# Two attention mixers of a hybrid decoder block: each as one program, with 256-column projection chunks and a merged instruction order

## The chip, the cores and the metric

The kernel runs on one NeuronCore of a Trainium2 chip. The metric is device time in microseconds (us) of one execution. TensorE (PE in the profile, PEld for its weight loads), VectorE (DVE), ScalarE (ACT), GpSimd (POOL) and SyncE (SP, here the queue that starts most transfers) each work through their own instructions in program order and meet at semaphores.

## The reference, cut to what matters

A first block (short convolution, sparse attention, gated delta rule, mixture of experts) is followed by four layers. Each layer is a mixer and a SwiGLU feed-forward; the change touches the mixers of the second and the fourth layer, on 256 tokens of width 1024 in float32.

```python
def swa_mixer(h, positions, w_in, sinks, w_out):        # second layer
    proj = h @ w_in                                     # 1024 -> 1280
    # 16 query heads of 64, 2 key and 2 value heads
    q = partial_rope(q); k = partial_rope(k)            # first 16 of the 64 numbers are rotated
    s = q k^T * 64**-0.5                                # only 0 <= qpos - kpos < B_WINDOW
    mx = max(max(s), sink); p = exp(s - mx)
    p = p / (sum(p) + exp(sink - mx))
    return (p v) @ w_out

def diff_mixer(h, positions, lam_init, w_in, lam_vec, norm_w, w_out):   # fourth layer
    proj = h @ w_in                                     # 1024 -> 3072
    # 8 heads with two 64-wide query and key maps each, values of 128
    p = softmax(causal(q k^T * 64**-0.5))
    a = p[:, :, 0] - lam * p[:, :, 1]
    out = head_rms_norm(a v, norm_w) * (1 - lam_init)
    return out @ w_out
```

## The kernel before, in words

The whole block is one program. Weights come through `Stream` (lines 455 to 532): pieces of 1 MB land in four raw buffers (`send`, on SP), ACT rounds a piece to its high part (`lift`, line 511), DVE subtracts to get its low part (`lower`, line 521), and PE multiplies three products of high and low parts (`product`, lines 548 to 551). Three pieces may be held as high and low parts; a piece is lifted once the piece three before it has been used.

`windowed` (lines 484 to 514) and `differential` (lines 757 to 794) are both written as a row of separate stages, each a `Block` of its own, so that no engine starts a stage before all have ended the one before:

- `project` (lines 681 to 780): PE multiplies the hidden state, two tiles of 128 tokens, with chunks of 512 columns (two pieces of four deep each); ACT copies the first token tile of a finished chunk out of PSUM, DVE the second (line 424). ACT lifts and DVE lowers the coming pieces beside that.
- `rotate` (lines 467 to 481): six DVE instructions over all heads. `windowed` then makes its band mask on POOL and copies its keys twice; `differential` computes `lam` in three small stages.
- `transpose_in` (lines 164 to 187), for queries and keys: PE turns 128x128 squares, ACT copies them out with the scale.
- `attention` (lines 226 to 371): 8 units of four heads (or maps) and one token tile. A unit is scored on PE, gets its mask added, its row maximum found and subtracted on DVE (lines 324 to 331), is raised by ACT (line 305), summed and inverted by DVE (lines 341 to 349), turned by PE (line 295), copied by ACT (line 311), multiplied with the values on PE (line 276) and stored by DVE (lines 358 and 360).
- `differential` ends with `rms_rows` (lines 190 to 223): five DVE passes over all of `y` and one POOL power.

`layer_tail` (lines 863 to 1227) follows: it turns `y` (line 967), multiplies with the output weights and does the feed-forward. Other mixers (`mlstm`, `hgrn`, and the sparse attention of the first block, whose exponentials with a row sum stand in line 2856) are already single programs in which `weave` (lines 554 to 564) merges generators of each engine: each generator yields a mark ahead of a group of instructions, and on each engine the group with the lowest mark is issued next. The marks fix the order; only semaphores decide when an instruction starts.

Of the kernel before, what the change touches and what calls it, by code (L numbers as in the profile page):

```python
# [161 lines left out]


def transpose_in(k, name, src, dst, n_tiles=8, scale=None, src_cols=None,
                 factor=1.0):

    nc, T, ps = k.nc, k.T, k.ps
    cols = src_cols or (lambda t, i: src[:, t, i * P:(i + 1) * P])
    with Stage(nc, name) as st:
        turned, copied = st.sem("turned"), st.sem("copied")  # L170
        block = st.block()

        @block.tensor
        def _(pe):
            for i in range(n_tiles):
                if i >= 8:
                    pe.wait_ge(copied, i - 7)
                for t in range(k.NT):
                    last = pe.transpose(ps[:, i % 8, t * P:(t + 1) * P], cols(t, i), k.ident[:])
                last.then_inc(turned, 1)  # L180

        @block.scalar
        def _(act):
            for i in range(n_tiles):
                act.wait_ge(turned, i + 1)
                act.activation(dst[:, i, :], ps[:, i % 8, :T], ACT.Copy if scale is None else ACT.Identity,
                               scale=factor if scale is None else scale[:, i:i + 1]).then_inc(copied, 1)


def rms_rows(k, name, src, dst, gain=None, groups=1, mean=True, factor=1.0, sq=None):  # L190


    nc, NT = k.nc, k.NT
    d = src.shape[2] // groups
    shape = [P, NT, groups, d]
    with Stage(nc, name) as st:
        sq = st.sb("sq", shape) if sq is None else sq
        ss = st.sb("ss", [P, NT, groups])
        step, summed, rooted = st.sem("step"), st.sem("summed"), st.sem("rooted")
        block = st.block()  # L200
        v = src.rearrange("p t (g d) -> p t g d", g=groups)
        w = dst.rearrange("p t (g d) -> p t g d", g=groups)
        sf = ss[:].rearrange("p t g -> p (t g)")
        c = 1.0 / d if mean else 1.0

        @block.vector
        def _(dve):
            after = Chain(dve, step)
            after(dve.tensor_tensor(sq[:], v, v, ALU.mult))
            after(dve.tensor_reduce(ss[:], sq[:], AX.X, ALU.add))  # L210

            dve.tensor_scalar(ss[:], ss[:], c / factor ** 2, 1e-6 / factor ** 2, ALU.mult, ALU.add
                              ).then_inc(summed, 1)
            dve.wait_ge(rooted, 1)
            op = dve.tensor_tensor(w, v, ss[:].unsqueeze(3).to_broadcast(shape), ALU.mult)
            if gain is not None:
                after(op)
                dve.tensor_tensor(w, w, gain.unsqueeze(1).unsqueeze(1).to_broadcast(shape), ALU.mult)

        @block.gpsimd  # L220
        def _(pool):
            pool.wait_ge(summed, 1)
            pool.tensor_tensor(sf, sf, k.nhalf[:, :NT * groups], ALU.pow).then_inc(rooted, 1)


def attention(k, name, units, q_of, k_of, v_of, bias_of, out_of, dv, sink_of=None, minus=None,
              keys=None):

    nc, ps = k.nc, k.ps
    G = len(units[0][0])
    keys = keys or (lambda t: list(range(t + 1)))
    NK = max(len(keys(t)) for _, t in units) * P
    O = G // 2 if minus else G
    with Stage(nc, name) as st:
        S = st.sb("S", [P, 2, G, NK])
        PT = st.sb("PT", [P, 2, O, NK])  # L240
        mx = st.sb("mx", [P, 2, G])
        sm = st.sb("sm", [P, 2, G])
        es = st.sb("es", [P, 2, G])
        step = st.sem("step")
        scored, biased, shifted, raised = st.sem("scored"), st.sem("biased"), st.sem("shifted"), st.sem("raised")
        mixed, turned, turned_out = st.sem("mixed"), st.sem("turned"), st.sem("turned_out")
        applied, stored, sunk = st.sem("applied"), st.sem("stored"), st.sem("sunk")
        block = st.block()


        sc = lambda u: ps[:, 2 * (u % 2):2 * (u % 2) + 2, :].rearrange("p b (g n) -> p g b n", n=256)
        pairs = lambda ap: ap.rearrange("p (g b) n -> p g b n", b=2)
        tr = ps[:, 4:6, :].rearrange("p b (g n) -> p (b g) n", n=256)
        ob = lambda u: ps[:, 6 + u % 2, :O * dv].rearrange("p (g n) -> p g n", n=dv)

        @block.tensor
        def _(pe):
            def scores(u):
                heads, t = units[u]
                if u >= 2:  # L260
                    pe.wait_ge(biased, u - 1)
                for g, h in enumerate(heads):
                    for i, kt in enumerate(keys(t)):
                        last = pe.matmul(sc(u)[:, g // 2, g % 2, i * P:(i + 1) * P], q_of(h, t), k_of(h, kt),
                                         start=True, stop=True)
                last.then_inc(scored, 1)

            def apply(u):
                heads, t = units[u]
                pe.wait_ge(turned_out, u + 1)  # L270
                if u >= 2:
                    pe.wait_ge(stored, u - 1)
                for g in range(O):
                    h = heads[2 * g] if minus else heads[g]
                    for i, kt in enumerate(keys(t)):
                        last = pe.matmul(ob(u)[:, g, :], PT[:, u % 2, g, i * P:(i + 1) * P], v_of(h, kt),
                                         start=i == 0, stop=i == len(keys(t)) - 1)
                last.then_inc(applied, 1)

            for u in range(min(2, len(units))):  # L280
                scores(u)
            for u, (heads, t) in enumerate(units):
                if u + 2 < len(units):
                    scores(u + 2)
                if u >= 1:
                    apply(u - 1)
                if minus:
                    pe.wait_ge(mixed, u + 1)
                else:
                    pe.wait_ge(raised, u + 1)  # L290
                if u >= 1:
                    pe.wait_ge(turned_out, u)
                for g in range(O):
                    for i, kt in enumerate(keys(t)):
                        last = pe.transpose(tr[:, g, i * P:(i + 1) * P],
                                            S[:, u % 2, 2 * g if minus else g, i * P:(i + 1) * P], k.ident[:])
                last.then_inc(turned, 1)
            apply(len(units) - 1)

        @block.scalar  # L300
        def _(act):
            for u, (heads, t) in enumerate(units):
                n = len(keys(t)) * P
                act.wait_ge(shifted, u + 1)
                act.activation(S[:, u % 2, :, :n], S[:, u % 2, :, :n], ACT.Exp).then_inc(raised, 1)
                if sink_of:
                    act.activation(es[:, u % 2, :], es[:, u % 2, :], ACT.Exp).then_inc(sunk, 1)
                act.wait_ge(turned, u + 1)
                if u >= 2:
                    act.wait_ge(applied, u - 1)  # L310
                act.activation(PT[:, u % 2, :, :n], tr[:, :O, :n], ACT.Copy).then_inc(turned_out, 1)

        @block.vector
        def _(dve):
            after = Chain(dve, step)

            def shift(u):
                heads, t = units[u]
                n = len(keys(t)) * P
                s, m, b = S[:, u % 2, :, :n], mx[:, u % 2, :], u % 2  # L320
                dve.wait_ge(scored, u + 1)
                if u >= 2:
                    dve.wait_ge(turned, u - 1)
                dve.tensor_tensor(pairs(s), sc(u)[:, :G // 2, :, :n], pairs(bias_of(heads, t)), ALU.add
                                  ).then_inc(biased, 1)
                dve.wait_ge(biased, u + 1)
                after(dve.tensor_reduce(m, s, AX.X, ALU.max))
                if sink_of:
                    after(dve.tensor_tensor(m, m, sink_of(heads), ALU.max))
                    after(dve.tensor_tensor(es[:, b, :], sink_of(heads), m, ALU.subtract))  # L330
# [3536 lines left out]
```

## Time and profile before

| what | value |
|---|---|
| median of 3 runs | 2680.09 us (2677.89 to 2682.85) |
| the profiled execution | 2685.51 us, of which 2683.6 us span from first to last instruction |
| PE busy | 2358.8 us (88%) |
| DVE busy | 1879.7 us (70%) |
| ACT busy | 1147.8 us (43%) |
| mean granted TensorE clock | 0.904 |
| mean DMA rate | 213 GB/s |

Busy time counts the modelled length of each instruction; matmuls overlap in the array, so that the distance from start to start tells more about PE than the length of one. The granted clock is 1.00 at 2.4 GHz and 0.50 at 1.2 GHz. A wait is named by the instruction that ended last before it was released.

### The profile page before, as it was taken

Reading aid. Unit: us, or ns where it says so; the run is one execution under the profiler, and the core shown is the slowest. Engines: PE = TensorE matmul, PEld = TensorE weight load, DVE = VectorE, ACT = ScalarE, POOL = GpSimd, SP = SyncE. Lnnn points to the kernel's source line nnn. Section 1 sums busy time; section 2 is a strip of 40 time slices with the busy share of each in tenths; the row PEclk is TensorE's granted clock in tenths of the full one; section 3 lists DMA queues with packets and bytes.
Section 4 is the critical chain, followed back from the end, with each engine's and each line's share of the span. In section 5 each row is a group of like instructions: output and inputs, shape, how many; then the busy total and the mean of one; then the engine's idle time right before and its main releaser. Section 6 shows DMA issues by size and latency. Waiting matters only on the chain. (4 is left out here: it accounts for less than half of the span.)

```text
span 2683.6 us, 33070 instructions
## 1 busy us (share of the span) xinstructions
PE 2358.8 (88%) x13313; PEld 2058.2 (77%) x13313; DVE 1879.7 (70%) x2047; ACT 1147.8 (43%) x1133; POOL 138.5 (5%) x250
## 2 busy tenths in 40 slices
PE   7799688899999999797998779997787997955997
PEld 7788467788787878686997668996776996744996
DVE  5676676588888888556886658865676885565545
ACT  3343143377776777343432324433433442322432
POOL 3000100000000000000110001100000110000000
PEclk9889887899999999898998779998898997957999
DMA  7641743399999999345992257964317991404552
GB/s 245 204 135 49 239 150 110 105 358 367 356 366 357 365 356 363 130 142 190 357 358 99 79 173 248 368 215 134 110 41 228 378 346 45 174 0 141 192 185 78
DMA packets 405035, 572.69 MB, mean 213 GB/s; under 512 B 68752, under 2 KB 296592, under 8 KB 404880
## 3 DMA queue, kind: packets, MB, share of 16 engines
q1 hardware_dynamic: 380688, 482.44, 54.2%
q0 software_dynamic: 24192, 88.09, 8.9%
q8 instruction: 108, 1.77, 0.3%
q14 instruction: 47, 0.39, 0.0%
HBM read 569.39 MB, written 1.05 MB: 213 GB/s over the span
## 5 line engine op out<-in xcount | busy, mean ns | idle before, releaser
L521 DVE TENSOR_TENSOR st_lo<-st_raw,st_hi 128x2048 fp32r<-128x2048 f32 (+1 forms) x194 | 441.9, 2280 | 335.3 <-ACT st_hi L511 335.0
L511 ACT CAST st_hi<-st_raw 128x2048 fp32r<-128x2048 f32 (+1 forms) x194 | 367.6, 1898 | 481.0 <-PE ps L551 318.0
L549 PE MATMUL ps<-sb_h_hi,st_hi 128*128 128x256 f32 x1600 | 460.2, 288 | 24.9 <-PEq L61 16.5
L550 PE MATMUL ps<-sb_h_lo,st_hi 128*128 128x256 f32 x1600 | 459.0, 287 | 0.0
L551 PE MATMUL ps<-sb_h_hi,st_lo 128*128 128x256 f32 x1600 | 459.0, 287 | 0.0
L521 DVE TENSOR_TENSOR es_lo<-es_raw,es_hi 128x2048 fp32r<-128x2048 f32 x192 | 428.4, 2285 | 1.1 <-ACT es_hi L511 0.6
L511 ACT CAST es_hi<-es_raw 128x2048 fp32r<-128x2048 f32 x192 | 367.6, 1915 | 85.2 <-PE ps L551 66.9
L549 PEld LDWEIGHTS ps<-sb_h_hi,st_hi 128*128 128x128 f32 x1600 | 314.0, 196 | 28.4 <-issue 17.8
L550 PEld LDWEIGHTS ps<-sb_h_lo,st_hi 128*128 128x128 f32 x1600 | 313.9, 196 | 1.4
L551 PEld LDWEIGHTS ps<-sb_h_hi,st_lo 128*128 128x128 f32 x1600 | 313.5, 196 | 0.0
L549 PE MATMUL ps<-st_hi,sb_h_hi 128*128 128x512 f32 (+2 forms) x416 | 168.4, 405 | 56.4 <-DVE st_lo L521 35.6
L549 PE MATMUL ps<-es_hi,moe_hg_hi 128*128 128x512 f32 x512 | 211.1, 412 | 1.0 <-PEq L61 1.0
L550 PE MATMUL ps<-es_lo,moe_hg_hi 128*128 128x512 f32 x512 | 203.0, 396 | 0.0
L551 PE MATMUL ps<-es_hi,moe_hg_lo 128*128 128x512 f32 x512 | 202.6, 396 | 0.0
L511 ACT CAST hs_hi<-hs_raw 128x1024 fp32r<-128x1024 f32 (+2 forms) x86 | 86.4, 1010 | 194.0 <-PE ps L551 99.1
L521 DVE TENSOR_TENSOR hs_lo<-hs_raw,hs_hi 128x1024 fp32r<-128x1024 f32 (+2 forms) x86 | 100.5, 1176 | 98.1 <-ACT hs_hi L511 97.7
L551 PE MATMUL ps<-st_hi,sb_h_lo 128*128 128x512 f32 (+2 forms) x416 | 164.9, 396 | 0.0
L550 PE MATMUL ps<-st_lo,sb_h_hi 128*128 128x512 f32 (+2 forms) x416 | 164.8, 396 | 0.0
L1190 DVE SCALAR_TENSOR_TENSOR t_ada<-t_aw,c,t_ada 128x1024 f32<-128x1024 f32 x126 | 156.7, 1279 | 0.1
L549 PE MATMUL ps<-st_hi,t_hid_hi 128*128 128x512 f32 x352 | 143.0, 406 | 0.0
L549 PEld LDWEIGHTS ps<-st_hi,sb_h_hi 128*128 128x128 f32 x416 | 83.8, 202 | 75.5 <-DVE st_lo L521 37.2
L550 PE MATMUL ps<-st_lo,t_hid_hi 128*128 128x512 f32 x352 | 139.3, 396 | 0.0
(666 smaller groups left out, 4166.6 us busy)
## 6 DMA issues: line engine op xcount, KB each, us to landing
st_raw<-in_ffn_w_in_dram SPq DMA_DIRECT2D x88, 1024.0 KB, 9.3
t_aw<-in_ada_w_dram POOLq DMA_DIRECT2D x144, 512.0 KB, 7.1
es_raw<-in_w_expert_gate_dram SPq DMA_DIRECT2D x128, 512.0 KB, 6.5
es_raw<-in_w_expert_up_dram SPq DMA_DIRECT2D x128, 512.0 KB, 8.1
es_raw<-in_w_expert_down_dram SPq DMA_DIRECT2D x64, 1024.0 KB, 7.5
st_raw<-in_ffn_w_out_dram SPq DMA_DIRECT2D x44, 1024.0 KB, 7.0
hs_raw<-in_w_in_dram SPq DMA_DIRECT2D x36, 512.0 KB, 6.5
st_raw<-in_hgrn_w_in_dram SPq DMA_DIRECT2D x16, 1024.0 KB, 7.3
```

Of the source, the lines that this page charges most:

```text
L511: act.copy(p.at(self.hi[:, m % self.held, :]), p.at(self.raw[:, n % self.slots, :])).then_inc(self.high, 1)
L521: dve.tensor_tensor(p.at(self.lo[:, m % self.held, :]), p.at(self.raw[:, n % self.slots, :]), p.at(self.hi[:, m % self.held, :]).bitcast(F ...
L549: pe.matmul(out, a_hi, b_hi, start=start, stop=False, skip_group_check=True)
L550: pe.matmul(out, a_hi, b_lo, start=False, stop=False, skip_group_check=True)
L551: return pe.matmul(out, a_lo, b_hi, start=False, stop=stop, skip_group_check=True)
L1190: op = dve.scalar_tensor_tensor(at, aw[:, m % 4, :], k.c[:, kb:kb + 1], at, ALU.mult, ALU.add)
```

## The change

`transpose_in`, `rms_rows`, `attention`, `rotate` and the small helper stages are taken out. A class `WovenHeads` holds one mixer as generators per engine, and `windowed` and `differential` give it their heads, marks and extra steps. The plan of the weights changes too: all pieces of the two projections are 256 columns wide and eight deep, in the order keys and values, then queries (`windowed`, 5 chunks), or keys, queries, values for two heads at a time (`differential`, 12 chunks). The amount of weights is the same.

Per chunk `c` (marks 10c): PE multiplies token tile 0 at 10c and token tile 1 at 10c+5. ACT at 10(c+1) waits for the chunk, copies both tiles out, and lifts the piece three ahead of the copied chunk. DVE at 10(c+1) lowers that piece, and at 10(c+1)+1 rotates the heads of chunk c. PE at 10(c+1)+4.9 turns the rotated chunk; ACT at 10(c+1)+7 copies it. Units are smaller: 512 numbers a row (two heads by 256 keys, or four by 128) in `windowed`, 256 or 512 in `differential`, twelve and sixteen units. The mask and the maximum stay on DVE; subtraction and row sum move into ACT's exponential, one per head. `differential` mixes its two maps with one factor, and its norm is done for two heads at a time (squares with a row sum on ACT, power on POOL, one DVE pass with the gain).

```diff
-        project(k, "wa_in", tokens_to(k, U), also=[(sinks[:], rows(A["swa_sinks_2"][0]))])
-        rotate(k, "wa_rope", U[:, :, 0:1152], 18, cos, sin, tmp)
...
-        attention(k, "wa_a", [(list(range(h, h + 4)), t) for t in range(NT) for h in range(0, H, 4)],
...
+    def pe_chunks(self, pe):
+        for c in range(self.end - self.first):
+            yield 10 * c
+            wh, wl = S.take(pe)
+            if c >= 2:
+                pe.wait_ge(self.drained, c - 1)
+            for t in range(2):
+                if t:
+                    yield 10 * c + 5
+                for kt in range(8):
+                    last = product(pe, k.ps[:, c % 2, t * HB:(t + 1) * HB], ...)
+            last.then_inc(S.used, 1)
+    def pe_preps(self, pe):
+        for n, (c, cols, dst, scale) in enumerate(self.preps):
+            yield 10 * (c + 1) + 4.9
+            pe.wait_ge(self.roped, n + 1)
+            if n >= 1:
+                pe.wait_ge(self.placed, n)
...
+    def pe_scores(self, pe):
+        for i, (t, maps, need) in enumerate(self.units):
+            yield self.at[i]
+            pe.wait_ge(self.placed, need)
...
+    def act_chunks(self, act):
+        for c in range(N + 1):
+            yield 10 * c
+            if c:
+                act.wait_ge(S.used, self.first + c)
+                act.copy(self.U[:, :, (c - 1) * HB:c * HB], ...).then_inc(self.drained, 1)
+            if c < N:
+                S.lift(act, self.first + c + S.held)
+    def act_preps(self, act):
+            yield 10 * (c + 1) + 7
+    def act_raises(self, act):
+            yield self.at[i] + 1.5
+            for j in range(n):
+                last = act.activation(s[:, j, :w], s[:, j, :w], ACT.Exp, bias=self.mx[:, i % 4, j:j + 1],
+                                      accum_out=self.sm[:, i % 4, j:j + 1])
+    def dve_chunks(self, dve):
+            yield 10 * c
+            S.lower(dve, self.first + c + S.held)
+    def dve_ropes(self, dve, cos, sin):
+            yield 10 * (c + 1) + 1
+            dve.wait_ge(self.drained, c + 1)
...
+    def dve_biases(self, dve):
+            yield self.at[i] + 1
+    def dve_mixes(self, dve):
+            yield self.turn_at[u] - 0.5
+    def dve_stores(self, dve):
+            yield self.turn_at[u] + self.lag + 1
...
+            c = b // 4 + 1                                   # windowed, b = 0 and 8
+            at += [10 * c + 19.9, 10 * c + 19.92, 10 * c + 29.9, 10 * c + 29.92, 10 * c + 34.9, 10 * c + 34.92]
+        turn_at = [a + 5 + 2.5 * (i % 2) for i, a in enumerate(at)]
...
+                at += [30 * g + 29.9 + 10 * t, 30 * g + 29.92 + 10 * t]      # differential, g = 0 to 3
+                turn_at.append(30 * g + 40.05 + 10 * t)
+        def act_squares(act):
+                yield turn_at[u] + w.lag + 1.5
+                act.wait_ge(w.stored, u + 1)
...
+        @block.tensor
+        def _(pe):
+            weave(w.pe_chunks(pe), w.pe_preps(pe), w.pe_scores(pe), w.pe_turns(pe), w.pe_applies(pe))
```

The lag between turns and products is 3 in `windowed` and 5 in `differential`.

## Rows read from the trace of the kernel before

**Rows 1.** Stretches: busy PE, PEld, DVE, ACT, POOL (instructions), then PEclk, DMA, GB/s

```profile
1484.00:1514.50 30.50, 30.41 (x144) 25.69 (x144) 15.00 (x9) 12.78 (x9) 0.00 (x0) 0.91 0.50 173
...
1525.60:1571.50 45.90, 37.57 (x240) 33.45 (x240) 37.89 (x72) 15.16 (x25) 0.00 (x0) 0.67 0.00 1
...
2275.00:2342.50 67.50, 66.98 (x288) 54.99 (x288) 33.19 (x19) 27.81 (x19) 0.00 (x0) 0.98 0.55 190
...
2361.00:2427.00 66.00, 31.54 (x162) 24.86 (x158) 48.95 (x73) 9.89 (x16) 0.00 (x0) 0.58 0.00 0
```

**Rows 2.** Timeline: first matmuls of the mixers, and first of the tails

```profile
1483.96 0.76 PE L549 MATMUL ps<-st_hi,sb_h_hi 128*128 128x512 f32 x1 [9.85 <-PEq L61]
...
1571.60 0.66 PE L967 MATMUL ps<-ident,sb_y 128*128 128x128 f32 x2 [0.85 <-PEq L61]
...
2275.10 0.76 PE L549 MATMUL ps<-st_hi,sb_h_hi 128*128 128x512 f32 x1 [9.84 <-PEq L61]
...
2438.75 0.66 PE L967 MATMUL ps<-ident,sb_y 128*128 128x128 f32 x2 [13.54 <-PEq L61]
```

**Rows 3.** Timeline: first and last of 48 matmuls of 256 columns

```profile
1508.50 0.28 PE L549 MATMUL ps<-st_hi,sb_h_hi 128*128 128x256 f32 x1
...
1514.13 0.28 PE L551 MATMUL ps<-st_hi,sb_h_lo 128*128 128x256 f32 x1
```

**Rows 4.** Groups of instructions in the fourth mixer, 2275 to 2440 us, shapes apart

```profile
L521 DVE TENSOR_TENSOR st_lo<-st_raw,st_hi 128x2048 fp32r<-128x2048 f32 x13 | 29.8, 2292 | 33.6 <-ACT st_hi L511 33.6
L511 ACT CAST st_hi<-st_raw 128x2048 fp32r<-128x2048 f32 x13 | 24.8, 1909 | 43.0 <-PE ps L551 28.6 <-DMA st_raw<-in_diff_w_in_dram 7.7 <-PEq L61 6.7
...
L424 ACT COPY df_U<-ps 128x512 f32<-128x512 f32 x6 | 3.5, 582 | 0.8 <-PE ps L551 0.8
...
L324 DVE TENSOR_TENSOR df_a_S<-ps,sb_causal 128x512 f32<-128x512 f32 x4 | 2.8, 689 | 12.3 <-PE ps L264 10.5 <-PE ps L295 1.7
...
L349 DVE SCALAR_TENSOR_TENSOR df_a_S<-df_a_S,df_lam 128x128 f32<-128x128 f32 x8 | 2.5, 349 | 0.1
L311 ACT ACTIVATE df_a_PT<-ps 128x512 f32<-128x512 f32 x4 | 2.4, 597 | 29.0 <-PE ps L295 29.0
...
L3777 ACT ACT_TABLE_LOAD x1 | 1.3, 1283 | 8.5 <-PEq L61 8.5
...
L3773 DVE TENSOR_TENSOR df_pr<-df_lv 128x64 f32<-128x64 f32 x1 | 0.2, 226 | 0.3 <-PEq L61 0.3
```

**Rows 5.** Exponentials with a row sum in the sparse attention, groups, whole span

```profile
L2856 ACT ACTIVATE ns_sc<-ns_sc,ns_mx 128x256 f32<-128x256 f32 x16 | 8.0, 500 | 16.2 <-DVE ns_mx L2989 16.2
L2856 ACT ACTIVATE ns_sc<-ns_sc,ns_mx 128x128 f32<-128x128 f32 x16 | 6.3, 394 | 16.4 <-DVE ns_mx L2989 16.4
L2856 ACT ACTIVATION_READ_ACCUMULATOR ns_sc<-ns_sc,ns_mx 128x1 f32 x32 | 6.0, 187 | 0.0
```

**Rows 6.** Timeline: ACT's first lifts that wait for landing, second and fourth mixer

```profile
1490.11 1.91 ACT L511 CAST st_hi<-st_raw 128x2048 fp32r<-128x2048 f32 x1 [4.22 <-DMA st_raw<-in_swa_w_in_dram]
...
2283.08 1.91 ACT L511 CAST st_hi<-st_raw 128x2048 fp32r<-128x2048 f32 x1 [6.06 <-DMA st_raw<-in_diff_w_in_dram]
```

**Rows 7.** Stretches of the third mixer, already merged by marks (columns as in rows 1)

```profile
1915.00:1921.00 6.00, 6.00 (x25) 5.49 (x26) 0.00 (x0) 2.31 (x2) 0.00 (x0) 0.60 0.00 0
...
1927.00:1933.00 6.00, 4.57 (x28) 4.57 (x29) 3.67 (x3) 3.81 (x4) 0.00 (x0) 0.75 0.25 96
1933.00:1939.00 6.00, 6.00 (x22) 5.00 (x22) 4.83 (x5) 1.92 (x1) 0.00 (x0) 0.68 0.48 175
1945.00:1951.00 6.00, 6.00 (x33) 4.91 (x31) 6.00 (x6) 2.78 (x2) 0.00 (x0) 1.00 0.50 175
```

**Rows 8.** Timeline of PE there: the matmul that ended a wait

```profile
1928.43 0.77 PE L3722 MATMUL ps<-hg_QF 128*128 128x64 f32 x5 [3.73 <-DVE hg_QF L3622]
```

**Rows 9.** Timeline: PE's turns of four squares, and the next group, second mixer

```profile
1541.90 0.61 PE L295 MATMUL ps<-ident,wa_a_S 128*128 128x128 f32 x4
1542.44 1.26 PE L264 MATMUL ps<-wa_kT,wa_qT 64*128 64x128 f32 x16
```

More of the change, by code:

```diff
@@ L161, in ahead @@
     return weights
[L164 to L187, printed above, removed]
@@ L190, in rms_rows @@
[L190 to L223, printed above, removed]
@@ L226, in attention @@
[L226 to L330, printed above, removed]
-                dve.tensor_tensor(s, s, m.unsqueeze(2).to_broadcast([P, G, n]), ALU.subtract
-                                  ).then_inc(shifted, 1)
-            def finish(u):
-                heads, t = units[u]
-                n = len(keys(t)) * P
-                s, l = S[:, u % 2, :, :n], sm[:, u % 2, :]
-                dve.wait_ge(raised, u + 1)
-                if u >= 2:
-                    dve.wait_ge(stored, u - 1)
-                after(dve.tensor_reduce(l, s, AX.X, ALU.add))
-                if sink_of:
-                    dve.wait_ge(sunk, u + 1)
-                    after(dve.tensor_tensor(l, l, es[:, u % 2, :], ALU.add))
-                after(dve.reciprocal(l, l))
-                if minus:
-                    after(dve.tensor_tensor(s, s, l.unsqueeze(2).to_broadcast([P, G, n]), ALU.mult))
-                    for g in range(O):
-                        last = dve.scalar_tensor_tensor(S[:, u % 2, 2 * g, :n], S[:, u % 2, 2 * g + 1, :n],
-                                                        minus(g), S[:, u % 2, 2 * g, :n], ALU.mult, ALU.add)
-                    last.then_inc(mixed, 1)
-            def store(u):
-                heads, t = units[u]
-                dve.wait_ge(applied, u + 1)
-                out = out_of(heads, t)
-                if minus:
-                    dve.tensor_copy(out, ob(u)).then_inc(stored, 1)
-                else:
-                    dve.tensor_tensor(out, ob(u), sm[:, u % 2, :].unsqueeze(2).to_broadcast([P, G, dv]),
-                                      ALU.mult).then_inc(stored, 1)
-            shift(0)
-            for u in range(len(units)):
-                if u + 1 < len(units):
-                    shift(u + 1)
-                if u >= 1:
-                    store(u - 1)
-                finish(u)
-            store(len(units) - 1)
@@ L3766, in differential @@
         pr, lam = sb("pr", [P, 2, D]), sb("lam", [P, 2])
[L3767 to L3772 removed]
+        qT, kT = sb("qT", [P, 8, T]), sb("kT", [P, 8, T])
+        sq, ss = sb("sq", [P, NT, 1024]), sb("ss", [P, 4, NT, 2])
@@ new lines, in differential @@
+        small, lam_step, dotted, opened = st.sem("small"), st.sem("lam_step"), st.sem("dotted"), st.sem("opened")
+        squared, spread, rooted, norm_step = st.sem("squared"), st.sem("spread"), st.sem("rooted"), st.sem("norm_step")
+        half = lambda h: slice((h % 2) * D, (h % 2 + 1) * D)
+        preps = []
+        for g in range(4):
+            for j, (dst, scale) in enumerate(((kT, 1.0), (qT, D ** -0.5))):
+                c = 3 * g + j
+                preps.append((c, lambda t, i, c=c: U[:, t, c * HB + i * P:c * HB + (i + 1) * P],
+                              dst[:, 2 * g:2 * g + 2, :], scale))
@@ new lines, in differential @@
+        units, turns, at, turn_at = [], [], [], []
+        for g in range(4):
+            for t in range(NT):
+                turns.append((t, (2 * g, 2 * g + 1), (len(units), len(units) + 1), 3 * g + 2))
+                units += [(t, (4 * g + s, 4 * g + 2 + s), 2 * g + 2) for s in range(2)]
+                at += [30 * g + 29.9 + 10 * t, 30 * g + 29.92 + 10 * t]
+                turn_at.append(30 * g + 40.05 + 10 * t)
+        w = WovenHeads(k, st, "df_in", U, preps, [(4, None)] * 8, units, turns, at, turn_at, 5,
+                       q_of=lambda m, t: qT[half(m), m // 2, t * P:(t + 1) * P],
+                       k_of=lambda m, n: kT[half(m), m // 2, :n],
+                       v_of=lambda h, kt: U[:, kt, (3 * (h // 2) + 2) * HB + h % 2 * P:(3 * (h // 2) + 2) * HB + (h % 2 + 1) * P],
+                       mask=lambda t, n: k.causal[:, t, :n],
+                       out_of=lambda t, hs: y[:, t, hs[0] * P:(hs[-1] + 1) * P].rearrange("p (h d) -> p h d", d=P),
+                       dv=P, lam=lam[:, 0:1])
@@ new lines, in differential, with _, act_lam @@
+        block = st.block()
+        done = lambda g: turn_at[2 * g + 1] + w.lag + 1
+        @block.sync
+        def _(sp):
+            sp.dma_start(lv[:], A["diff_lambda_2"][0].partition_broadcast(P)).then_inc(small, 16)
+            sp.dma_start(gain[:], rows(A["diff_norm_2"][0])).then_inc(small, 16)
+            S.send(sp, w.end + S.held - 1)
+        def act_lam(act):
+            yield 7
+            act.wait_ge(dotted, 1)
+            act.activation(lam[:], lam[:], ACT.Exp).then_inc(opened, 1)
@@ new lines, in act_squares, with dve_lam @@
+        def act_squares(act):
+            for u, (t, outs, of, v) in enumerate(turns):
+                yield turn_at[u] + w.lag + 1.5
+                act.wait_ge(w.stored, u + 1)
+                for j, h in enumerate(outs):
+                    last = act.activation(sq[:, t, h * P:(h + 1) * P], y[:, t, h * P:(h + 1) * P], ACT.Square,
+                                          accum_out=ss[:, h // 2, t, h % 2:h % 2 + 1])
+                last.then_inc(squared, 1)
+        def dve_lam(dve):
+            after = Chain(dve, lam_step)
+            yield 5
+            dve.wait_ge(small, 32)
@@ L3794, in differential, with dve_norms @@
-        rms_rows(k, "df_n", y[:], y[:], gain[:], groups=H, factor=1.0 - lam_init)
+        def dve_norms(dve):
+            for g in range(4):
+                yield done(g) + 3
+                dve.wait_ge(squared, 2 * g + 2)
+                dve.tensor_scalar(ss[:, g], ss[:, g], 1.0 / (P * keep ** 2), 1e-6 / keep ** 2, ALU.mult, ALU.add
+                                  ).then_inc(spread, 1)
+                yield done(g) + 8
+                dve.wait_ge(rooted, g + 1)
+                for t in range(NT):
+                    for h in (2 * g, 2 * g + 1):
+                        at_h = y[:, t, h * P:(h + 1) * P]
+                        dve.scalar_tensor_tensor(at_h, at_h, ss[:, g, t, h % 2:h % 2 + 1], gain[:], ALU.mult, ALU.mult)
```

289 lines of the change are left out of this document (209 added, 80 removed).

## The prediction

> **What bounds the kernel now.** I read the stretches first, then the timeline's ends, then the groups by shape. The second mixer runs from 1483.96 to 1571.60, 87.6 us, the fourth from 2275.10 to 2438.75, 163.7 us [rows 2]. Both begin with a stretch in which PE works all the time, ACT and DVE less than half of it, and the clock is nearly full (30.5 us at 0.91, 67.5 us at 0.98); both end in an attention of 45.9 and 66 us in which PE has real work for less than half of the time and the clock is at 0.67 and 0.58 [rows 1]. There DVE is the longest, with units that wait for each other's small steps. The reader should see two regimes one behind the other. PE is not idle for want of weights, except that ACT waits once at each start for a landing [rows 6].
>
> **The change, part by part.** *Removed:* the whole of the serial stretches, the two-tile copies on DVE, the subtraction and row sum of the softmax, and the last norm over all of `y`. *Added:* smaller instructions. *Moved:* the attention into the projection. What it is worth is set by whether PE, in its new program order, finds its data in time. So I walk the order of the marks with durations of rows.
>
> Prices. A matmul of 256 columns starts every (1514.13 - 1508.50)/47 = 0.12 us [rows 3], so half a chunk (24) takes 2.85 us and a chunk 5.7. Turning a square takes (1542.44 - 1541.90)/4 = 0.135 us [rows 9]; I take that for every 128 columns of scores and products. ACT's copy of a chunk takes 0.58 and a lift 1.91, together 2.5; a lower takes DVE 2.3 [rows 4]. A mask or a maximum over 512 numbers takes 0.69 [rows 4], so a unit's pass with negation and gaps takes 1.65 us, or 1.8 with the sinks; with 256 numbers, about 1.1 (between the 0.23 of 64 numbers and that 0.69 [rows 4]). The rotation of one chunk has 64 numbers an instruction, no row has exactly that: by the 0.23 of 64 numbers [rows 4], six with partial overlap and one dependent step give 1.15; the bounds are 0.9 and 1.4. Two exponentials with row sums take 2 x (0.39 + 0.19), less an overlap, 1.0, or 1.2 at 256 numbers [rows 5]; two squares with a row sum have no row, I take 1.0 too (nearest row the same form), with bounds of 0.8 and 1.2. A copy of 512 numbers takes ACT 0.6 [rows 4]. A store takes 0.45 (the same two rows of DVE). The new program ends and starts two stages instead of some fifteen; that is within what is counted below.
>
> *The loop that decides.* PE turns chunk c between the halves of chunk c+1, and nothing behind that turn can pass it. The turn waits for the rotation; on DVE the rotation stands behind the lower of the piece three ahead; that lower waits for ACT's lift, and the lift stands behind ACT's copy of chunk c. So from the end of chunk c to its turn there are 2.5 + 2.3 + 1.15 = 5.95 us, and PE has a half chunk, 2.85 us, to do meanwhile. PE waits at each rotated chunk, where before it never waited between chunks [rows 1].
>
> *Fourth mixer, one group of three chunks (keys, queries, values of two heads), from ACT's copy of the turned queries on:*
> - ACT copies out the values and lifts, 2.5; DVE lowers, 2.3, and passes over the two units of tile 0, 2.2; ACT raises the second, 1.0: 8.0. (PE's chunk of keys, 5.7, lies beside.)
> - ACT copies out the keys and lifts, 2.5; lower 2.3; two passes over tile 1, 3.3; rotation 1.15: 9.25.
> - PE turns the keys, 0.6, second half of the queries, 2.85, products of tile 0, 0.5; DVE stores, 0.45; ACT squares, 1.0, and, behind that in its order, copies the turned keys, 0.6: 6.0.
> - ACT copies out the queries and lifts, 2.5; lower 2.3; rotation 1.15: 5.95.
> - PE turns the queries, 0.6, second half of the values, 2.85, products, 0.7; store 0.45, squares 1.0, copy of the queries 0.6: 6.2.
>
> Sum 35.4 us at full clock. PE's own work in it is 3 x 5.7 + 32 x 0.135 = 21.4, so that PE waits 14 us, in pieces of about 6.5, 4.7 and 2 to 3. Group 0 has no attention beside it: PE's first chunk, ACT held until about 10 by the landing [rows 6] and its lift, the table load of 1.28 [rows 4] and `lam`, two loops, 33 in all. After the last group its attention stands alone: passes 5.5, raise 1.1, mix 1.3, turn, copy and products 2.5 at half clock, store, squares, norm on three engines 4.5 (four passes of 0.35 in it [rows 4]), and waits between, 17. At full clock: 33 + 3 x 35.4 + 17 = 156, against 163.7: -7.5.
>
> *Second mixer:* chunk 0 at half clock at first (0.09 of 30.5 us is missing [rows 1], 5.5 us at half), 8.3; chunk 1 with the copies of keys 10; chunk 2 one loop and a half, 9.4; chunks 3 and 4 have two passes (3.6) between lower and rotation, 13.5 and, with turns, copies and scores behind each other, 15.9. That is 57 at the last chunk. Half of the units are still to come, since their queries come last: six passes, 10.8, one rotation, 1.15, mixes and stores, 4, two waits of DVE for scores, 4.5, and the chain of the last two units, 7.5: 28. Sum 85 against 87.6: -2.6.
>
> *The clock.* In the third mixer, merged in the same way, a wait of PE of 3.73 us [rows 8] was followed by stretches at 0.75 and 0.68, that is (0.25 + 0.32) x 6 / 0.5 = 6.8 us at half speed, and behind another wait a stretch stood at 0.60, 4.8 us at half; where PE was busy throughout, 1.00 [rows 7]. Half speed behind a wait hits just the half chunk that is on the path: a loss between 0 and 2.85 us; I take 2.4, half of 4.8. There are eight waits above 3 us in the fourth mixer, 19, and 2 more for the shorter ones, and four in the second, 9.6. So the sum becomes -10 + 21 + 9.6 = **+21 us**: fourth mixer 177.5, second 94.5. The Trainium skill ("TensorE: Matmul & The Clock Gate", section "HAM oscillation — how this bites in real kernels") says that a loop whose waits are long enough throttles PE again in every pass; it speaks against this change, and [rows 7] agree. Without that, the sum would be the -10.
>
> *Other edits.* The same 1 MB pieces now land in rows of 1 KB rather than 2 KB; only the landing at each start is uncovered [rows 6], worth 0 to 2 us each; I take 0, as ACT waits there only once. The output weights are still fetched two pieces ahead, so the wait for them in the tail stays as it is. POOL's masks and powers lie beside other work.
>
> Against the profiled execution: 2685.5 + 21 = 2706.5. That execution is 5.4 us above the median, so I forecast 2701 for the median.
>
> **Rivals.**
> 1. *PE is the bound.* If rotations come in time, the mixers last as long as PE's work: second 28.5 + 164 x 0.135 + 2.7 of half clock + 8 of tail = 61, fourth 4 x 21.4 + 17 + 1.3 = 104; 86 us less, 2594. For it: PE is only half used in the attention [rows 1]. It decides where the loop of 5.95 us falls under the 2.85 us of half a chunk; the lift and lower in front of the rotation alone take 4.2 [rows 4], so I give it 0.08. "Perfetto Trace Analysis" of the Trainium skill, section "Optimization Strategy", says that regimes with different busiest engines may gain by being interleaved; rows 1 show such regimes, but the rule does not see the order in which one engine must wait.
> 2. *The loop as said, but the clock stays up.* Then -10: 2670. It needs that waits of 4 to 6 us cost no clock, against [rows 7] and for the 0.98 of an unbroken projection [rows 1]. 0.20.
> 3. *The loop at half clock throughout.* If PE has no unbroken stretch in which the clock comes back, each group loses the rest of both half chunks and some 4 us of the key chunk, 5 us more, 15 in all, the second mixer 6 and the ends 4: 2726. 0.10.
> 4. *Nothing much:* gains and losses within 5 us, between forecast and rival 2; 0.12.
>
> **How the numbers follow.** The forecast has 0.50, rival 1 has 0.08, 2 has 0.20, 3 has 0.10, 4 has 0.12. Anything within 0.2% (5.4 us) can't be told from no change. Faster: rivals 1 and 2, 0.28; same 0.12; slower 0.60. The range takes in rival 2 with a few us of the rotation's and squares' bounds (12 rotations and 8 pairs of squares, 3 to 4 us each way) and above the forecast the worst clock of nearly every wait: 2664 to 2725. It leaves out rival 1 and the upper part of rival 3. The forecast's own range is 2690 to 2715.
>
> **What would show it.** Right: matmuls of the turned chunk wait for DVE's rotation 3 to 6 us at a time, some eight plus four times; DVE waits for ACT's lift; the granted clock in the merged mixers falls to about 0.75; the fourth lasts 170 to 185 us, the second 90 to 98. Wrong: PE without waits over 1 us inside the mixers (rival 1), a clock above 0.9 beside long waits (rival 2), or the time going to landings.

## The result, and the profile after

The changed kernel takes 2695.53 us (median of five runs, 2691.39 to 2698.78), the kernel before 2679.78 in the same comparison. The ratio is 1.0055, interval 1.0040 to 1.0069: slower by 15.75 us, where +21 was forecast. The profiled execution took 2691.48 us, with a span of 2689.7.

The first view is the timeline around the ends of the two mixers in the changed kernel: the first lift of each, which starts within 0.03 us of its first matmul, and the first turn of the stage behind it (the answers to [rows 2]).

```profile
1480.09 1.90 ACT L268 CAST st_hi<-st_raw 128x2048 fp32r<-128x2048 f32 x1 [6.68 <-PEq L61]
1580.19 1.08 PE L724 MATMUL ps<-ident,sb_y 128*128 128x128 f32 x4 [0.78 <-PEq L61]
2281.14 1.90 ACT L268 CAST st_hi<-st_raw 128x2048 fp32r<-128x2048 f32 x1 [6.67 <-PEq L61]
2445.96 1.30 PE L724 MATMUL ps<-ident,sb_y 128*128 128x128 f32 x5 [3.95 <-PEq L61]
```

The second mixer lasts 100.1 us instead of 87.6, the fourth 164.8 instead of 163.7. By these spans nearly all of the loss lies in the shorter mixer, and the longer one, for all its new order, gained nothing. The stretches of the changed kernel answer to [rows 1]:

```profile
core 0: us, PE busy (x) PEld busy (x) DVE busy (x) ACT busy (x) POOL busy (x), PEclk, DMA share, GB/s
1480.00:1510.00 30.00, 23.67 (x149) 23.29 (x150) 11.29 (x18) 9.88 (x8) 2.80 (x2) 0.79 0.53 176
...
1530.00:1550.00 20.00, 16.41 (x91) 14.16 (x89) 10.78 (x34) 8.75 (x32) 0.00 (x0) 0.74 0.00 0
1550.00:1580.20 30.20, 25.84 (x125) 23.06 (x123) 11.75 (x41) 11.52 (x39) 0.00 (x0) 0.57 0.01 1
...
2313.00:2348.00 35.00, 25.74 (x187) 24.52 (x187) 16.03 (x36) 13.05 (x30) 0.00 (x0) 0.89 0.32 104
2348.00:2383.00 35.00, 24.33 (x181) 23.05 (x181) 17.61 (x42) 13.99 (x34) 1.01 (x1) 0.88 0.20 68
2383.00:2418.00 35.00, 25.58 (x181) 24.30 (x179) 16.46 (x36) 13.99 (x34) 1.01 (x1) 0.85 0.00 1
2418.00:2446.00 28.00, 13.70 (x71) 11.59 (x72) 11.89 (x40) 7.83 (x32) 2.01 (x2) 0.68 0.00 1
```

The serial regimes are gone: every stretch has work on PE, DVE and ACT. But no engine fills its stretch, and the clock, 0.98 in the projection before [rows 1], is now 0.85 to 0.89 in the fourth mixer's groups and 0.57 in the last 30 us of the second. Taken over the whole of each mixer, the views of stretches show what the change did to PE, first for the kernel before, then for the changed one:

```profile
1483.96:1571.60 87.64, 72.31 (x405) 62.91 (x405) 56.16 (x89) 31.67 (x44) 0.75 (x2) 0.75 0.17 61
2275.10:2438.75 163.65, 106.96 (x488) 87.57 (x489) 95.52 (x107) 45.33 (x53) 2.91 (x1) 0.74 0.23 79
```

```profile
1480.06:1580.19 100.13, 81.11 (x468) 74.54 (x469) 42.16 (x110) 39.97 (x93) 2.80 (x2) 0.74 0.16 53
2281.12:2445.96 164.84, 109.69 (x744) 103.39 (x745) 73.73 (x174) 59.89 (x139) 4.04 (x4) 0.82 0.24 78
```

PE stood idle for 72.0 us in the two mixers before and for 74.2 after: its idle time did not go, it got another cause. It was busy for 11.5 us more, with more and smaller matmuls and in part at half clock. The mean clock of a whole mixer did not fall in the fourth (0.82 against 0.74); what fell is the clock beside the projection.

What PE waits for stands in the timeline at its turns of a rotated chunk (in brackets: us that PE stood idle, and who released it):

```profile
1494.70 0.66 PE L3288 MATMUL ps<-ident,wa_KD 128*128 128x128 f32 x4 [3.29 <-DVE wa_KD L3401]
1505.58 0.66 PE L3288 MATMUL ps<-ident,wa_U 128*128 128x128 f32 x4 [2.99 <-DVE wa_U L3397]
1519.51 0.84 PE L3288 MATMUL ps<-ident,wa_U 128*128 128x128 f32 x4 [4.79 <-DVE wa_U L3397]
1534.87 1.12 PE L3288 MATMUL ps<-ident,wa_U 128*128 128x128 f32 x4 [3.59 <-DVE wa_U L3397]
...
2300.01 1.12 PE L3288 MATMUL ps<-ident,df_U 128*128 128x128 f32 x4 [8.56 <-DVE df_U L3397]
2311.53 0.97 PE L3288 MATMUL ps<-ident,df_U 128*128 128x128 f32 x4 [2.94 <-DVE df_U L3397]
2332.84 1.12 PE L3288 MATMUL ps<-ident,df_U 128*128 128x128 f32 x4 [5.30 <-DVE df_U L3397]
2345.32 0.66 PE L3288 MATMUL ps<-ident,df_U 128*128 128x128 f32 x4 [3.95 <-DVE df_U L3397]
```

The other two groups repeat the last two lines. All twelve waits together are 14.7 + 38.6 = 53.3 us. Why the wait of 5.30 is so long is seen on ACT and DVE just before it:

```profile
2324.11 0.56 ACT L3341 COPY df_U<-ps 128x512 f32<-128x512 f32 x1
2324.58 1.91 ACT L268 CAST st_hi<-st_raw 128x2048 fp32r<-128x2048 f32 x1
2326.52 2.29 DVE L278 TENSOR_TENSOR st_lo<-st_raw,st_hi 128x2048 fp32r<-128x2048 f32 x1 [1.20 <-ACT st_hi L268]
2328.73 0.68 DVE L3415 TENSOR_TENSOR df_sc<-ps,sb_causal 128x512 f32<-128x512 f32 x1
...
2331.76 0.22 DVE L3392 TENSOR_TENSOR df_tmp<-df_U,sb_cos 128x64 f32<-128x64 f32 x1
2332.57 0.22 DVE L3397 TENSOR_TENSOR df_U<-df_tmp 128x64 f32<-128x64 f32 x1
```

ACT has the chunk out at 2324.67. The rotation needs nothing else, and takes 1.0 us, but it stands on DVE behind the lower, which stands behind the lift, and then behind two passes over scores (2328.73 to 2331.8): PE turns at 2332.84, 8.7 us after the copy began. Before, a rotation ran once for the whole mixer, with no lower near it (`rotate`, lines 3467 to 3481 of the kernel before; `windowed` stands there from line 3484 and `differential` from line 3757).

### The profile page after: what moved, and what is told of

The parts are those of the page before. It is cut to its first block and busy times, and to the rows that moved or that the text cites. A ratio compares the mean times of both kernels' runs of the same rounds, so it can differ in the third digit from the quotient of the medians.

```text
span 2689.7 us, 33824 instructions
## 1 busy us (share of the span) xinstructions
PE 2370.0 (88%) x13633; PEld 2085.5 (78%) x13633; DVE 1843.8 (69%) x2135; ACT 1170.0 (43%) x1268; POOL 140.0 (5%) x253
## 5 line engine op out<-in xcount | busy, mean ns | idle before, releaser
L306 PE MATMUL ps<-st_hi,sb_h_hi 128*128 128x256 f32 (+2 forms) x544 | 202.9, 373 | 51.9 <-DVE st_lo L278 31.1
L307 PE MATMUL ps<-st_lo,sb_h_hi 128*128 128x256 f32 (+2 forms) x544 | 196.9, 362 | 0.0
L308 PE MATMUL ps<-st_hi,sb_h_lo 128*128 128x256 f32 (+2 forms) x544 | 195.5, 359 | 0.0
L306 PEld LDWEIGHTS ps<-st_hi,sb_h_hi 128*128 128x128 f32 x544 | 119.2, 219 | 67.8 <-DVE st_lo L278 32.7
L278 DVE TENSOR_TENSOR hs_lo<-hs_raw,hs_hi 128x1024 fp32r<-128x1024 f32 (+2 forms) x86 | 100.3, 1175 | 92.6 <-ACT hs_hi L268 92.1
```

Source lines behind the costliest of these rows:

```text
L278: dve.tensor_tensor(p.at(self.lo[:, m % self.held, :]), p.at(self.raw[:, n % self.slots, :]), p.at(self.hi[:, m % self.held, :]).bitcast(F ...
L306: pe.matmul(out, a_hi, b_hi, start=start, stop=False, skip_group_check=True)
L307: pe.matmul(out, a_hi, b_lo, start=False, stop=False, skip_group_check=True)
L308: return pe.matmul(out, a_lo, b_hi, start=False, stop=stop, skip_group_check=True)
```

## The experiments

Times are medians; each ratio is to the kernel before, run on the same chip in the same comparison (2682.3 us for the first four runs, 2683.1 for the last four). On the theory the loop by which PE waits for a rotation that is queued behind lift, lower and passes makes the time, and the clock adds to it.

### One mixer at a time

The first run weaves only the second mixer, the other only the fourth; the mixer that is left is that of the kernel before. The edit is the plan's line and the function, here for the first:

```diff
-           [("df_in", [p for g in range(0, 1024, HB) for c in (1024, 0, 2048) for p in columns(df, 8, c + g, c + g + HB)])]]
+           [("df_in", columns(A["diff_w_in_2"][0], 8, 0, 3072))]]
```

> Only the second mixer is woven; the fourth is that of the kernel before. Theory (both woven mixers lose by the wait of PE for the rotation, the second more, since six units are left behind its last chunk): the second mixer takes about 100 us instead of 87.6, so the kernel takes about 2680 + 12 = 2692, a ratio to the kernel before of 1.003 to 1.006. Rival (the time that the change costs is spread over the kernel and not made in the mixers): no more than half of the +15.75, ratio below 1.003.

> Only the fourth mixer is woven; the second is that of the kernel before. Theory: the fourth lasts 165 us, as in the changed kernel's profile, against 163.7 before, so the kernel takes 2680 + 1 to 4, ratio 1.000 to 1.0015. The forecast as it was written (177.5 us, by half clock behind each of eight waits) would give +14, ratio 1.005. If the second mixer's change is harmless and the fourth holds the loss: +12 or more.

The second alone takes 2694.87 us, ratio 1.0046 (1.0029 to 1.0063), and its mixer 100.4 us. The fourth alone takes 2690.07, ratio 1.0028 (1.0017 to 1.0039), and its mixer 165.0. So the second mixer holds more of the loss, as the spans say; in its run the mixer, 12.8 us longer than before, accounts for all of the 12.5 us of the medians. The fourth's ratio is above what was expected of it: its span is longer by 1.3 us than before, and the runs by 7.7. The two ratios add up to 0.0074, which with their intervals agrees with the 0.0055 of both. Where the other 6 us of that run lie is left open. In its profile 1.4 us more than before lie between the mixers and 1.8 behind the fourth; in the changed kernel's profile the same parts are 2.6 and 1.1 shorter than before.

### The rotation ahead of the lower

```diff
     def dve_ropes(self, dve, cos, sin):
...
-            yield 10 * (c + 1) + 1
+            yield 10 * (c + 1) - 0.5
```

> On VectorE, in both woven mixers, the rotation of a chunk stands ahead of the lower of the piece three ahead and ahead of the passes beside it, instead of behind them. Loop theory: from the end of a chunk to its turn there are then ACT's copy 0.58 and the rotation 1.0, together 1.6 us, less than the 2.85 us of half a chunk, so the matmuls of the turned chunk wait 0 to 1 us instead of 3 to 8.6, twelve times; a group of the fourth mixer falls from 36.5 us to between 24 and 29, the fourth mixer to 120 to 140, the second to 80 to 88; the kernel takes 2640 to 2670, under both the changed kernel (2695.5) and the one before (2679.8). Rival (ACT's lift and DVE's lower are the pace of the weights, and the wait for the rotation only shows it): PE then waits for the lower of its weights instead, and the kernel stays within 5 us of the changed one.

It takes 2636.81 us, ratio 0.9838 (0.9821 to 0.9855): 58 us less than the changed kernel by the two ratios, for one number, and faster than both. The second mixer lasts 79.2 us, the fourth 128.1; the time and the second mixer lie a little under the ranges expected. The timeline of this run at PE's turns has only these two with a wait above 1 us, one at the start of each mixer:

```profile
1494.72 0.66 PE L3288 MATMUL ps<-ident,wa_KD 128*128 128x128 f32 x4 [2.04 <-DVE wa_KD L3401]
...
2276.49 0.66 PE L3288 MATMUL ps<-ident,df_U 128*128 128x128 f32 x4 [3.54 <-DVE df_U L3397]
```

So 53.3 us of these waits became 5.6, and no wait for a lower took their place: the rival falls. The mixers gained 57.7. Their stretches, as shown above for the changed kernel, are in this run:

```profile
1482.36:1561.56 79.20, 66.66 (x468) 61.52 (x469) 42.09 (x110) 39.27 (x93) 2.80 (x2) 0.89 0.20 67
2261.57:2389.64 128.07, 101.75 (x745) 95.74 (x745) 73.61 (x174) 59.82 (x139) 4.04 (x4) 0.87 0.31 101
```

PE stood idle for 38.9 us instead of 74.2: of the 47.7 us of waits that went, 12.4 came back as others, the largest for mixed maps (12.0 us in the fourth mixer, 5.8 in the changed kernel). And PE was busy for 22.4 us less (14.4 in the second mixer, 8.0 in the fourth) with the same matmuls. That part is the clock, which at 0.89 and 0.87 is not at its best here either, as stretches of this run show:

```profile
1532.00:1562.00 30.00, 23.12 (x151) 19.98 (x150) 14.22 (x48) 14.34 (x47) 0.00 (x0) 0.87 0.00 1
...
2316.00:2342.00 26.00, 22.57 (x186) 21.57 (x186) 17.36 (x41) 13.13 (x31) 1.02 (x1) 1.00 0.25 82
```

As many matmuls as a group of the fourth mixer has (186) fit into 26 us at full clock. From keys to keys the groups take 28.7 and 26.8 us, where they took 36.2 and 36.8 at 0.85 to 0.89. And the second mixer's tail ran mostly at full clock, at 0.5 in the changed kernel. The same steps of the tail stand here in the timelines of the changed kernel, then of this run:

```profile
1560.58 1.97 PE L3329 MATMUL ps<-wa_U,wa_PT 128*128 128x64 f32 x8
1562.47 2.07 PE L3299 MATMUL ps<-wa_kT,wa_qT 64*128 64x128 f32 x8
1564.48 1.11 PE L3316 MATMUL ps<-ident,wa_sc 128*128 128x128 f32 x4
```

```profile
1545.20 1.16 PE L3299 MATMUL ps<-wa_kT,wa_qT 64*128 64x128 f32 x8
1547.12 0.66 PE L3316 MATMUL ps<-ident,wa_sc 128*128 128x128 f32 x4 [0.77 <-ACT wa_sc L3360]
...
1549.74 1.00 PE L3329 MATMUL ps<-wa_U,wa_PT 128*128 128x64 f32 x8
```

At half clock a unit costs PE 2.07 + 1.11 + 1.97 = 5.15 us, at full 2.8. From the end of the last chunk to the stage behind, the changed kernel takes 1580.2 - 1545.2 = 35.0 us, this run 1561.6 - 1531.4 = 30.2; PE is busy for 30.7 and 23.3 us of that.

### Work in the wait, to keep the clock

```diff
     def pe_preps(self, pe):
...
-            pe.wait_ge(self.roped, n + 1)
             if n >= 1:
                 pe.wait_ge(self.placed, n)
+            for i in range(24):
+                pe.matmul(k.ps[:, 2, :k.T], k.h_hi[:, i % 8, :P], k.h_hi[:, i % 8, :], start=True, stop=True)
+            pe.wait_ge(self.roped, n + 1)
```

> Ahead of each of the twelve waits for the rotation, PE does 24 matmuls of 256 columns whose result nobody reads (2.9 us at full clock; the bank is overwritten by the turned chunk right behind). Theory that half clock behind each wait is what the waiting costs beside the wait itself, 2.4 us each, as forecast: the clock in the fourth mixer's groups rises from 0.87 to above 0.95, and the kernel gains 15 to 29 us against the changed one, about 2670 to 2680. Theory that this term was over-sized: the kernel stays within 6 us of 2695, and where a wait was shorter than the filler (the fifth chunk of the second mixer had none) it costs up to 3 us each.

It takes 2680.90 us, ratio 0.9989 (0.9979 to 1.0000), 18 us less than the changed kernel by the ratios. The rotation comes no sooner; PE only does useless work until then. Yet the loss is gone: the fourth mixer lasts 156.7 us (8.1 less), the second 93.1 (7.0 less). The timeline of this run at the turn that was 5.30 late, and the stretch around it:

```profile
2325.84 3.11 PE L3286 MATMUL ps<-sb_h_hi 128*128 128x256 f32 x24
2331.39 0.66 PE L3290 MATMUL ps<-ident,df_U 128*128 128x128 f32 x4 [2.43 <-DVE df_U L3399]
```

```profile
2313.00:2345.00 32.00, 28.49 (x224) 27.33 (x224) 16.05 (x36) 12.93 (x29) 0.00 (x0) 0.95 0.28 93
```

3.11 us of filler and 2.43 of rest are the old wait; the clock of the stretch is 0.95 instead of 0.89. In the second mixer the filler ahead of the last turn, where PE had not waited, took 5.3 us; if all of that lay on the path, the mixer would stand at about 88 without it. So half clock behind the waits costs about 8 us in the fourth mixer and, by that estimate, 12 in the second. PE's busy time gave the same another way: 8.0 and 14.4 us. The gain lies in the range of the first theory, near its low end, but it is shared out otherwise than forecast (21 and 9.6).

### One link of the loop

```diff
-            yield 10 * (c + 1) + 1
+            yield 10 * (c + 1) + 0.5
```

> As the changed kernel, but DVE rotates a chunk directly behind the lower, ahead of the two passes over scores that stood between them (keys of three groups in the fourth mixer, 3.3 us; two chunks of the second, 2 to 3.6 us). Loop theory with every link in it (lift, lower, passes): the waits for the rotated keys of groups 1 to 3 fall from 5.1 to about 1.8 to 2.5, the fourth mixer from 164.8 to 152 to 157, the second from 100 to 94 to 98; all other waits stay, so the kernel gains 10 to 18 us of the 58 that the rotation ahead of both gave: 2677 to 2686. Rival (the passes are the whole of it, lift and lower are covered): it gains 40 or more, about 2645. Rival (only lift and lower count): under 4 us.

It takes 2672.57 us, ratio 0.9961 (0.9948 to 0.9974); mixers 92.1 and 153.9 us. In this run's timeline a group begins with these turns (keys, queries, keys of the next):

```profile
2320.59 0.66 PE L3288 MATMUL ps<-ident,df_U 128*128 128x128 f32 x4 [2.27 <-DVE df_U L3397]
2331.82 0.66 PE L3288 MATMUL ps<-ident,df_U 128*128 128x128 f32 x4 [3.96 <-DVE df_U L3397]
...
2352.50 0.66 PE L3288 MATMUL ps<-ident,df_U 128*128 128x128 f32 x4 [1.95 <-DVE df_U L3397]
```

The keys wait 2.0 to 2.3 us instead of 5.1, less by the two passes; the queries wait 3.95 as before, since no pass stood ahead of them. Both links count: of the 57.7 us that the rotation ahead of everything took off the two mixers, 18.9 come with the passes alone, the other 39 once lift and lower go too; both rivals fall. The gain, 19 us by the spans and 25 by the ratios, is above the range that was expected, which counted the waits alone: PE stood idle for 12.2 us less in the two mixers and was busy for 6.7 less. Where the clock came back is less clear, as it stood at 0.95 from 2320 to 2352 but at 0.85 in the group behind.

### More matmuls ahead of the turn

Here DVE keeps the changed kernel's order, and PE gets a whole chunk to do instead of a half.

```diff
     def pe_preps(self, pe):
...
-            yield 10 * (c + 1) + 4.9
+            yield 10 * (c + 1) + 9.85
...
     def act_preps(self, act):
...
-            yield 10 * (c + 1) + 7
+            yield 10 * (c + 1) + 9.95
```

> As the changed kernel (DVE's order unchanged), but PE turns a chunk behind the whole next chunk instead of between its halves, and ACT copies it out just ahead of that chunk's own copy. Loop theory: 5.95 us of loop stand against 5.7 us of matmuls instead of 2.85, 9.25 for the keys; the waits for rotated queries fall from 4 to under 1 us, those for keys from 5.1 to about 3; but scores then follow at once and wait 1 to 2 us for the copy. The fourth mixer about 140 to 152, the second 86 to 96, the kernel 2665 to 2685. Rival (the wait only shows another bound, so that what PE does meanwhile is of no account): within 5 us of 2695.

It takes 2640.12 us, ratio 0.9840 (0.9818 to 0.9862); mixers 91.8 and 122.9 us. The loop is as long as before, yet by the ratios the time is 58 us less than the changed kernel's: what counts is the loop against PE's work beside it. In this run's timeline, the keys of a group, the scores behind the queries, the next keys, and the group's stretch:

```profile
2315.51 0.66 PE L3288 MATMUL ps<-ident,df_U 128*128 128x128 f32 x4 [1.71 <-DVE df_U L3397]
2324.96 0.79 PE L3299 MATMUL ps<-df_kT,df_qT 64*128 64x128 f32 x8 [1.28 <-ACT df_qT L3350]
2341.05 0.66 PE L3288 MATMUL ps<-ident,df_U 128*128 128x128 f32 x4 [1.68 <-DVE df_U L3397]
```

```profile
2315.00:2341.00 26.00, 22.58 (x186) 21.54 (x186) 17.95 (x46) 14.55 (x37) 1.01 (x1) 1.00 0.41 129
```

It did better than expected. PE had more beside the loop of the keys than the 5.7 us of a chunk (scores and products too), which may be why; and waits of 1.3 and 1.7 us left the clock at 1.00 here. The second mixer gained less: its waits for rotations fell from 14.7 to 1.1 us, but the mixer by only 8.3, since other waits came in (3.1 and 1.1 us for exponentials, four of 0.7 for turned chunks) and its clock stayed at 0.74.

### What is late next

Two more edits on top of the rotation in front. The mixing of two maps is put ahead of the rotation that waits for a chunk's end, and then ACT's squares behind its copy of the turned chunk:

```diff
     def dve_mixes(self, dve):
...
-            yield self.turn_at[u] - 0.5
+            yield self.turn_at[u] - 0.6
```

```diff
         def act_squares(act):
...
-                yield turn_at[u] + w.lag + 1.5
+                yield turn_at[u] + w.lag + 2.2
```

> Rotation ahead of lower, and the mixing of two maps ahead of the rotation that is due beside it. In the version with the rotation alone in front, PE waits 2.55 to 2.95 us three times for the mixed map of tile 1, since the mixing stands on DVE behind a rotation that waits for the end of a chunk. If that order makes the wait: the three waits fall below 0.5 us, the fourth mixer goes from 128 to 119 to 123, the kernel from 2636.8 to 2628 to 2632. If something else ends last there (the exponential on ACT): the same within 2 us.

> As the one before, and ACT's squares of a finished tile stand behind its copy of the turned chunk instead of ahead of it. PE waits 1.72 us three times for that copy ahead of the scores. If the squares hold it: those waits fall below 0.5 us, a further 3 to 5 us off, 2624 to 2628; if the copy waits for ACT's other work: no change within 2 us.

The first takes 2627.40 us, ratio 0.9786 (0.9769 to 0.9803), with mixers of 75.8 and 120.6: 55.7 us under the kernel before. A stretch of its fourth mixer, nearly a group long:

```profile
2308.00:2332.00 24.00, 21.72 (x179) 20.64 (x179) 17.71 (x42) 12.85 (x34) 0.49 (x1) 1.00 0.27 89
```

PE is now busy for nine tenths of it, at full clock. With the squares moved too it takes 2626.68, ratio 0.9782 (0.9765 to 0.9800): no difference that can be told. The waits ahead of the scores did go, but PE's waits for mixed maps went from 4.7 to 7.5 us and those for rotations from 4.8 to 6.3 in the fourth mixer, which lasted 118.4 us. The second lasted 77.1, though no instruction of it changed place. By its ratio, the version with rotation and mix in front is as good as any here.

## Why the prediction was right, and where it was not

- *The loop that decides*: right, and shown. From ACT's copy of the keys to their turn 9.25 us were forecast and 8.7 measured, for the queries 5.95 and 5.7 (2339.64 to 2345.32). The waits were forecast at about 6.5, 4.7 and 2 to 3 in a group; two came, 5.1 and 3.95, and the third, at the scores, took 1.7. They came where they were forecast: eight in the fourth mixer, of 2.9 to 8.6 us, and four in the second. Shortening the loop on DVE's side and giving PE more to do beside it each took most of the 53.3 us away (5.6 and 10.8 were left), and 58 us of time with them.
- *The fourth mixer at full clock, 156*: right in size. With the clock mostly kept, it was 156.7, and a group from keys to keys 35.0 and 35.9 us, where 35.4 were forecast.
- *The clock in the fourth mixer, 19 + 2 us*: over-sized, and this is the larger miss. The step failed that takes 2.4 us for each of eight waits. The stretches stood at 0.85 to 0.89 instead of 0.75, the filler gave back 8.1 us, 1 for each wait, and in the run with the rotation in front PE was busy for 8.0 less. A stretch of 35 us at 0.88 has 0.12 x 35 / 0.5 = 8.4 us at half clock, and where PE waits in them the clock costs nothing; the 2.4 put nearly all of it on PE's work. The Trainium skill ("TensorE: Matmul & The Clock Gate", section "HAM oscillation — how this bites in real kernels") says that a loop whose waits are long enough throttles PE anew in every pass. The trace agrees with that in each group (0.89, 0.88 and 0.85), and the filler gives its size here.
- *The second mixer at full clock, 85, and its clock, 9.6*: both a little low. With the filler, less what the last one cost, it came to about 88, and half clock took 12 to 14. The miss lies behind the last chunk. Up to its end the mixer took 65.1 us, where 57 + 9.6 = 66.6 were forecast; behind it 35.0, where the forecast had 28 and put half clock at nothing. PE was busy there for 7.4 us more than in the run with the rotation in front. The four waits ahead of it were 14.7 us together.
- *Readings of [rows 1] and [rows 7]*: "PE has real work for less than half of the time" holds for the attention of the fourth mixer (31.54 of 66 us), not of the second, where PE was busy for 37.57 of 45.9, so that there was less to gain there. And "where PE was busy throughout, 1.00" leaves out two of its own rows: 6.00 of 6.00 us busy at 0.60 and at 0.68.
- So +21 was a sum of errors of both signs, and that it came so near is in part luck: the fourth mixer came out 12.7 us shorter than forecast (164.8 against 177.5), the second 5.6 longer (100.1 against 94.5). Both lie outside the ranges that were to show the forecast right (170 to 185 and 90 to 98), and the loss lies mostly in the mixer that was to have the smaller part of it. By their spans the two mixers cost 12.5 + 1.2 = 13.7 us, by the medians the change costs 15.75. The two profiled executions differ by only 6.0, because the changed kernel's was 3.9 us shorter ahead of the second mixer, 2.6 between the mixers and 1.1 behind the fourth; the stage behind a mixer, `layer_tail`, is the same in both kernels.
- *Rival 1* (PE the bound) was wrong for this change, but it is what the order with rotation and mix in front comes near to: 75.8 and 120.6 us against its 61 and 104. *Rival 2* (the loop without the clock) was wrong for the same reason that the filler helps. *Rival 3* asked for half clock throughout; only the second mixer's tail had it. *Rival 4* (within 5 us) falls by the interval: 0.40% of 2680 is 10.7 us.

## What to carry to other kernels

When serial stages are woven into one program, each engine's order decides. Follow the item that the bounding engine waits for back through every queue, and count what stands ahead of it that it doesn't need: here a small rotation of 1.0 us stood behind 4.2 us of weight preparation, for a piece that PE began only 25 us later (lowered by 2328.8, begun at 2353.7), and behind two passes; moving it ahead was worth 58 us, nearly four times what the change had cost. The same wait shrinks from the other side, if the waiting engine is given as much work as the loop is long. And a wait costs more than its length: of the 57.7 us that the mixers gained, 35.3 were idle time of PE and 22.4 the same matmuls at a higher clock.

## What was not expected of the hardware

The clock did not come back in the second mixer's tail, though PE had little idle time there. In the changed kernel it fell to 0.5 from about 1554 on, behind a wait of 1.52 us at 1552.3, and stayed there until the mixer's end; over those 25 us PE was busy for 22.4. One stretch of the changed kernel, and one of the run with the rotation in front, at about the same steps of the program:

```profile
1560.00:1565.00 5.00, 5.00 (x23) 4.08 (x20) 3.77 (x12) 2.10 (x8) 0.00 (x0) 0.50 0.00 0
```

```profile
1542.00:1547.00 5.00, 4.27 (x32) 3.61 (x32) 2.94 (x9) 1.61 (x5) 0.00 (x0) 1.00 0.00 0
```

At 0.50 PE was busy all the time, at 1.00 it was not. So a full row of PE's busy time doesn't tell the clock. In the second run PE had come to these units from an unbroken chunk at 1.00; in the first it had had 3.59 us of wait and a stretch at 0.5 not long before. That alone doesn't decide it. The three versions with the rotation in front (alone, with the mix, with the squares too) give every engine the second mixer's instructions in the same order, and all come to the tail from such a chunk at 1.00; yet the clock falls at different places, and the mixers last 79.2, 75.8 and 77.1 us. Here are the same steps, from one group of scores to the second turn behind it, with the mix in front and then with the squares moved too:

```profile
1541.51:1547.23 5.72, 2.63 (x22) 2.35 (x21) 3.69 (x13) 5.15 (x22) 0.00 (x0) 1.00 0.00 1
```

```profile
1543.60:1549.70 6.10, 4.72 (x21) 4.33 (x21) 3.36 (x10) 4.74 (x21) 0.00 (x0) 0.50 0.01 1
```

PE is busy for 2.1 us more at 0.50, but the stretch is only 0.4 longer, since PE waits in it anyway. In the run with the filler the clock did come back in this tail: it had fallen at a wait of 1.5 us, as in the changed kernel, PE then did the 24 filler matmuls without a break (5.3 us from 1552.3), and the units behind them ran at full clock:

```profile
1557.44:1563.10 5.66, 5.54 (x46) 4.80 (x44) 1.69 (x6) 1.67 (x3) 0.00 (x0) 1.00 0.00 0
```

Why it falls at one step in one execution and not in another is left open, and a difference of 3 us between the spans of two mixers may be that alone.
